# A float32 encoder layer on one core: only the weights' lower halves are stored, and the upper halves are rounded anew in each tile

**Trace summary.** The page is one execution under the profiler, slowest core; times in us unless marked ns, Lnnn a source line. Parts: engine busy times, 40 slices in busy tenths (PEclk is TensorE's granted clock), DMA queues, the critical chain, the costliest instruction groups (busy, mean ns, idle before and its releaser), DMA issues.

```text
span 2828.9 us, 32937 instructions
## 1 busy us (share of the span) xinstructions
PE 2814.2 (99%) x12994; PEld 2350.1 (83%) x12994; DVE 1546.9 (55%) x3002; ACT 734.8 (26%) x1005; POOL 139.1 (5%) x63
## 2 busy tenths in 40 slices
PE   9999999999999999999999999999999999999998
PEld 7888888888888888888888888888888888888887
DVE  6895777756377345553347734555334772455521
ACT  5333344433122112221112201222112220222200
POOL 3003400024000000000000000000000000000000
PEclk9999999999999999999999999999999999999999
DMA  8667988898744555556564455555656435555555
GB/s 305 235 236 268 317 284 288 292 322 318 244 149 164 180 215 191 194 194 233 208 224 148 164 193 209 193 193 193 235 211 215 153 142 211 204 193 194 193 208 177
DMA packets 125227, 614.57 MB, mean 217 GB/s; under 512 B 13841, under 2 KB 17937, under 8 KB 77457
## 3 DMA queue, kind: packets, MB, share of 16 engines
q1 hardware_dynamic: 125073, 612.47, 61.3%
HBM read 474.00 MB, written 138.41 MB: 216 GB/s over the span
## 4 chain that ended last, share of the span: by engine, by line
PE 94%; DVE 2%; DMA 1%; SPq 0%; ACT 0%; issue 0%; POOL 0%; POOLq 0%; DVEq 0%
PE bank L1161 27%; PE bank L1162 27%; PE bank L1168 27%; PE bank L1226 2%; PE bank L1228 2%; PE bank L1227 2%; PE bank L1241 1%; DMA w_split<-w_both 1%; PE bank L1335 1%; PE bank L1358 1%; PE bank L1352 1%; PE bank L1363 1%; PE bank L1356 1%; PE bank L1177 0%; PE bank L1174 0%; PE bank L1175 0%
## 5 line engine op out<-in xcount | busy, mean ns | idle before, releaser
L1161 PE MATMUL bank<-h_hi,w_both 128*128 128x512 f32 x2400 | 939.4, 391 | 0.5 <-ACT sig_nf L599 0.5
L1162 PE MATMUL bank<-h_lo,w_both 128*128 128x512 f32 x2400 | 934.5, 389 | 0.0
L1168 PE MATMUL bank<-h_hi,w_both 128*128 128x512 f32 x2400 | 593.4, 389 | 0.0
L1168 PEld LDWEIGHTS bank<-h_hi,w_both 128*128 128x128 f32 x2400 | 450.5, 188 | 93.5
L1161 PEld LDWEIGHTS bank<-h_hi,w_both 128*128 128x128 f32 x2400 | 450.6, 188 | 93.3 <-ACT sig_nf L599 0.9
L1162 PEld LDWEIGHTS bank<-h_lo,w_both 128*128 128x128 f32 x2400 | 450.7, 188 | 92.7
L1051 DVE TENSOR_TENSOR z<-bank,rms_inv 128x512 f32<-128x512 f32 x176 | 121.8, 692 | 338.6 <-PE bank L1168 338.3
L1064 DVE SCALAR_TENSOR_TENSOR conv<-z,params,conv 128x512 f32<-128x512 f32 x352 | 263.5, 750 | 6.2
L1162 PE MATMUL bank<-g_lo,w_both 128*128 128x512 f32 x682 | 265.3, 389 | 0.0
L1161 PE MATMUL bank<-g_hi,w_both 128*128 128x512 f32 x682 | 265.3, 389 | 0.0
L488 ACT ACTIVATE w_both<-raw 128x1024 fp32r<-128x1024 f32 x122 | 129.4, 1060 | 343.4 <-PE bank L1168 285.4
(11 more groups left out here) (259 smaller groups left out, 3163.7 us busy)
## 6 DMA issues: line engine op xcount, KB each, us to landing
w_both<-w_split SPq DMA_DIRECT2D x372, 1024.0 KB, 4.8
w_split<-w_both SPq DMA_DIRECT2D x248, 512.0 KB, 5.7
raw<-w_units SPq DMA_DIRECT2D x123, 512.0 KB, 5.3
x_in<-x_t SPq DMA_DIRECT2D x32, 256.0 KB, 5.6
res<-x_t SPq DMA_DIRECT2D x32, 256.0 KB, 5.1
out<-res SPq DMA_DIRECT2D x24, 256.0 KB, 6.9
out<-res SPq DMA_DIRECT2D x16, 128.0 KB, 1.9
raw<-w_units SPq DMA_DIRECT2D x2, 256.0 KB, 4.2
```

Source lines behind the costliest of these rows:

```text
L1161: pe.matmul(dst, w_hi[slot][:, off + k, :], rhs_hi(k), start=first and k == 0, stop=False)
L1162: pe.matmul(dst, w_hi[slot][:, off + k, :], rhs_lo(k), start=False, stop=False)
L1168: mm = pe.matmul(dst, w_lo[slot][:, off + k, :], rhs_hi(k), start=False, stop=last and k == n - 1)
```

**Starting point.**

- time, median of 3: 2831.51 us
- profiled execution: its own time, its span: 2830.65 us, 2828.9 us
- granted TensorE clock: 0.998
- busy: TensorE, VectorE, ScalarE, GpSimd: 2814.2, 1546.9, 734.8, 139.1 us
- HBM read, written: 474.00 MB, 138.41 MB
- traffic between 350 and 700 us, and between 1800 and 2200 us: 300 and 206 GB/s

**Task.**

```python
h = rmsnorm(x, mix_norm)
u, v, q, f, i, og, gates = split(h @ w_in)
a = gmlp(gelu(u), gelu(v))                    # 128-position blocks, 4 heads
b = hgrn2(q, f, i, og)                        # gated linear recurrence, 4 heads
y = sigmoid(gate_a) * (a @ w_br_gm) + sigmoid(gate_b) * (b @ w_br_hg)
x = x + y @ w_out
z = rmsnorm(x, ffn_norm) @ w_up               # 1024 -> 2 * 2816, then a causal conv of width 3
gate, val = split(conv(z))
x = x + (silu(gate) * val) @ w_down
out = rmsnorm(x, final_norm)
```

**Patch.** The stores of the upper halves and the tensor `w_split` are gone; a tensor `w_lower` of half the size holds the lower halves. In tiles 1 to 3 the load queue fetches the lower half of a unit and, two units ahead, the raw unit; ScalarE rounds the raw unit into the upper half, for unit n + 2 after unit n is done, as in tile 0. The ring has two slots each of upper, lower and raw; the very last unit uses a third slot in `h_hi`, which is free by then. A lower half is asked for when the unit two before it is done.

```diff
-    w_both = [place(f"w_both{i}", [P, 2, KD, P], F32R, at_ring + 2 * i * UNIT) for i in range(3)]
-    w_hi, w_lo = ([w[:, n, :, :] for w in w_both] for n in range(2))
+    w_hi = [place(f"w_hi{i}", [P, KD, P], F32R, at_ring + i * UNIT)[:, :, :] for i in range(2)]
+    w_lo = [place(f"w_lo{i}", [P, KD, P], F32R, at_ring + (2 + i) * UNIT)[:, :, :] for i in range(2)]
     raw = [place(f"raw{i}", [P, KD, P], F32, at_ring + (4 + i) * UNIT) for i in range(2)]
...
-    w_split = nc.dram_tensor("w_split", (UNITS, P, 2, KD, P), F32R, kind="Internal").ap()
+    w_lower = nc.dram_tensor("w_lower", (UNITS, P, KD, P), F32R, kind="Internal").ap()
     def slot_of(t, u):
-        return u % 2 if t == 0 else (t * UNITS + u - UNITS + 2) % 3
+        return 2 if (t, u) == (NT - 1, UNITS - 1) else u % 2
+    for n, w in enumerate((w_hi, w_lo)):
+        w.append(h_hi[:, 2 * n:2 * n + 2, :].rearrange("p a (b q) -> p (a b) q", q=P))
     def weights_here(pe, t, u, lo):
-        if t:
-            pe.wait_ge(both_in[slot_of(t, u)], 16 * turn_of(t, u))
-        else:
+        if t == 0:
             pe.wait_ge(lo_made if lo else hi_made, u + 1)
+            return
+        pe.wait_ge(hi_made, t * UNITS + u + 1)
+        if lo:
+            slot = slot_of(t, u)
+            pe.wait_ge(lo_in[slot], 16 * ((t - 1) * (UNITS // 2) + u // 2 + 1 if slot < 2 else 1))
...
         def first_tile(u):
             s = u % 2
-            sp.wait_ge(hi_made, u + 1)
-            sp.dma_start(w_split[u, :, 0, :, :].bitcast(F32), w_hi[s].bitcast(F32)).then_inc(hi_out[s], 16)
             sp.wait_ge(lo_made, u + 1)
-            if u + 2 < UNITS:
-                load_raw(u + 2)
-            sp.dma_start(w_split[u, :, 1, :, :].bitcast(F32), w_lo[s].bitcast(F32)).then_inc(lo_out[s], 16)
+            load_raw(u + 2)
+            sp.dma_start(w_lower[u].bitcast(F32), w_lo[s].bitcast(F32)).then_inc(lo_out[s], 16)
         def later_tile(t, u):
-            g, s = t * UNITS + u - UNITS, slot_of(t, u)
-            if g == 0:
-                sp.wait_ge(lo_made, UNITS)
-            else:
-                sp.wait_ge(unit_done, UNITS + g - 2)
...
-            sp.dma_start(w_both[s][:, :, :, :].bitcast(F32), w_split[u].bitcast(F32)).then_inc(both_in[s], 16)
+            n, s = t * UNITS + u, u % 2
+            sp.wait_ge(unit_done, n - 1 if n + 1 < NT * UNITS else n - 2)
             if t == 1:
+                sp.wait_ge(lo_out[s], 16 * (u // 2 + 1))
+                if u < 2:
+                    sp.wait_ge(lo_out[s], 16 * (UNITS // 2))
+            sp.dma_start(w_lo[slot_of(t, u)].bitcast(F32), w_lower[u].bitcast(F32)).then_inc(lo_in[slot_of(t, u)], 16)
+            if n + 2 < NT * UNITS:
+                sp.wait_ge(hi_made, n + 1)
+                load_raw(n + 2)
...
         def unit_behind(t, u, i=0):
-            u += i
-            act.wait_ge(unit_done, t * UNITS + u + 1)
-            if t or u + 2 >= UNITS:
-                return
-            slot = u % 2
-            act.wait_ge(raw_in[slot], 16 * (u // 2 + 2))
-            act.wait_ge(hi_out[slot], 16 * (u // 2 + 1))
-            act.activation(w_hi[slot], raw[slot][:, :, :], ACT.Copy).then_inc(hi_made, 1)
+            n = t * UNITS + u + i
+            act.wait_ge(unit_done, n + 1)
+            upper(n + 2)
+        def upper(n):
+            if n < NT * UNITS:
+                act.wait_ge(raw_in[n % 2], 16 * (n // 2 + 1))
+                act.activation(w_hi[slot_of(*divmod(n, UNITS))], raw[n % 2][:, :, :], ACT.Copy).then_inc(hi_made, 1)
...
                     if (t, p, j) == (NT - 1, KD // 2 - 1, 1):
+                        upper(NT * UNITS - 1)
                         continue
...
-                if not t:
-                    weights_here(pe, t, u, True)
+                weights_here(pe, t, u, True)
                 for k in range(n):
                     mm = pe.matmul(dst, w_lo[slot][:, off + k, :], rhs_hi(k), start=False, stop=last and k == n - 1)
```

More of the change, by code:

```diff
@@ L269, in build @@
     raw_in = [sem("raw_in0"), sem("raw_in1")]
-    hi_out = [sem("hi_out0"), sem("hi_out1")]
     lo_out = [sem("lo_out0"), sem("lo_out1")]
-    both_in = [sem("both_in0"), sem("both_in1"), sem("both_in2")]
+    lo_in = [sem("lo_in0"), sem("lo_in1"), sem("last_lo_in")]
     hi_made, lo_made, unit_done = sem("hi_made"), sem("lo_made"), sem("unit_done")
@@ L337, in level_out @@
         return bank[b][:, half * TT // 2:(half + 1) * TT // 2]
-    w_split = nc.dram_tensor("w_split", (UNITS, P, 2, KD, P), F32R, kind="Internal").ap()
+    w_lower = nc.dram_tensor("w_lower", (UNITS, P, KD, P), F32R, kind="Internal").ap()
     def slot_of(t, u):
-        return u % 2 if t == 0 else (t * UNITS + u - UNITS + 2) % 3
-    def turn_of(t, u):
-        return (t * UNITS + u - UNITS) // 3 + 1
+        return 2 if (t, u) == (NT - 1, UNITS - 1) else u % 2
+    for n, w in enumerate((w_hi, w_lo)):
+        w.append(h_hi[:, 2 * n:2 * n + 2, :].rearrange("p a (b q) -> p (a b) q", q=P))
     def weights_here(pe, t, u, lo):
-        if t:
-            pe.wait_ge(both_in[slot_of(t, u)], 16 * turn_of(t, u))
-        else:
+        if t == 0:
             pe.wait_ge(lo_made if lo else hi_made, u + 1)
+            return
[3 more added lines that the diff above has]
+            pe.wait_ge(lo_in[slot], 16 * ((t - 1) * (UNITS // 2) + u // 2 + 1 if slot < 2 else 1))
     block = nc.Block()
@@ L360, in _, with load_raw @@
     def _(sp):
-        def load_raw(u):
+        def load_raw(n):
+            u = n % UNITS
             src = w_units[(u + KD // 2) % KD if u < U_HEAD else u]
-            if u == 0:
+            if n == 0:
                 sp.dma_start(raw[0][:, 0:NC, :], src[:, 0:NC, :]).then_inc(half_unit_in, 16)
@@ L372, in first_tile @@
             s = u % 2
-            sp.wait_ge(hi_made, u + 1)
-            sp.dma_start(w_split[u, :, 0, :, :].bitcast(F32), w_hi[s].bitcast(F32)).then_inc(hi_out[s], 16)
             sp.wait_ge(lo_made, u + 1)
-            if u + 2 < UNITS:
-                load_raw(u + 2)
-            sp.dma_start(w_split[u, :, 1, :, :].bitcast(F32), w_lo[s].bitcast(F32)).then_inc(lo_out[s], 16)
+            load_raw(u + 2)
+            sp.dma_start(w_lower[u].bitcast(F32), w_lo[s].bitcast(F32)).then_inc(lo_out[s], 16)
         def later_tile(t, u):
-            g, s = t * UNITS + u - UNITS, slot_of(t, u)
-            if g == 0:
-                sp.wait_ge(lo_made, UNITS)
-            else:
-                sp.wait_ge(unit_done, UNITS + g - 2)
-            if 0 < g < 3:
-                for out_of in (hi_out, lo_out):
-                    sp.wait_ge(out_of[s], 16 * (UNITS // 2))
-            if t == 1:
-                for out_of in (hi_out, lo_out):
-                    sp.wait_ge(out_of[u % 2], 16 * (u // 2 + 1))
-            sp.dma_start(w_both[s][:, :, :, :].bitcast(F32), w_split[u].bitcast(F32)).then_inc(both_in[s], 16)
+            n, s = t * UNITS + u, u % 2
+            sp.wait_ge(unit_done, n - 1 if n + 1 < NT * UNITS else n - 2)
+            if t == 1:
+                sp.wait_ge(lo_out[s], 16 * (u // 2 + 1))
[5 more added lines that the diff above has]
+                load_raw(n + 2)
         def load_x(tile, c):
```

**Effect.** Change in run time: +0.24%.

The changed kernel took 2837.71 us (median of 11 runs, 2835.89 to 2841.57) against 2830.83 us before in the same session (2829.24 to 2832.06). The ratio is 1.0024 with a 95% interval of 1.0016 to 1.0032: slower by a quarter of a per cent, a small effect that is clear of the measurement's spread. The span of the profiled execution went from 2828.9 to 2834.6 us, 5.7 us, where the medians are 6.9 us apart. The two slowest executions of the changed kernel, 2840.68 and 2841.57 us, had a mean granted TensorE clock of 0.997, the other nine 0.998 or 0.999.

A forecast was written before the change was run, and what follows sets the result against it. The prediction took TensorE to bound the kernel almost everywhere. Its terms, -1.4 - 1 + 1.5 and about 1.5 us for small waits in the token units, came to no change, near 2832 us, range 2827 to 2843.

The forecast's parts named there:

- Nothing counts unless a unit comes late: Almost everywhere: TensorE is the bound, so DMA removed or ScalarE work added matters only if a 5.4 us unit is late.
- The 372 added roundings stall nothing: Tiles 1 to 3: 372 more ScalarE roundings of 1.06 us, 394 us in all, expected to cause no stall.
- The lower half just fits in the token units: Token units: lower half needed 5.4 us after its request, 512 KB alone estimated to take between 3 and 4 us.
- The 1.5 us set down for this: Token units: about 1.5 us added to the forecast for small waits.
- the strongest way to slower: Tiles 1 to 3: 24 token units each wait 0.6 us for lower halves, giving 2846 us; slower by over 0.2%: 0.27.
- Saving 1.4 us at the end of tile 0: End of the first tile: the store and reload round trip goes, and with it TensorE's wait of 1.4 us.
- About 1 us from the stores left out in tile 0: Elsewhere in the first tile: little left to win from the removed stores, perhaps 1 us.
- 1 to 2 us in the tail: Tail: the half-width unit lasts about 2.8 us, so the last but one lower half comes some 1 to 2 us late.

**Why the time came out in the range, and what the prediction missed.**

The forecast was no change, 2832 us, in a range of 2827 to 2843. The time was 2837.7 us, in the range, but slower by 0.24%; slower by over 0.2% had been given a chance of 0.27, and within 0.2% one of 0.65. That the range holds it is partly luck: its upper part was meant for lower halves that land late, and those cost nothing but 0.7 us in the tail. The main cause of the measured outcome, 6.0 us lost by TensorE, is the residual's loads, which the forecast did not look at. They are issued in the same load queue as the weights, at fixed steps of it. The change made that queue run 6.5 us later against TensorE, where 4.6 us would have been covered, and left their place in it. With the loads put one step earlier in the changed kernel, and nothing else changed, the time was 2829.80 us, the ratio to the kernel before 0.9998 (0.9989 to 1.0006). With the loads put one step later in the kernel before, it became slower by a ratio of 1.0010 (1.0001 to 1.0019), with a stall of the same kind at the same place, 3.75 us in all.

- **"Nothing counts unless a unit comes late": the step that failed.** It is true of weights, but a unit is also held up when its bank is not emptied. TensorE stalled 5.0 us for VectorE's residual add, in three waits of up to 1.8 us, and lost 6.0 us there in all, worked out from the starts of the matmuls. The forecast weighed the smaller look-ahead, three units to two, for the lower halves alone; it applies to everything that the queue issues behind them.
- **The 372 added roundings stall nothing: right for ScalarE, not for the load queue.** ScalarE went from 735 to 1097 us busy, and with the residual loads early enough no time was lost in tiles 1 to 3. But the queue's next raw load waits for a rounding, and that is 1.1 us of the 6.5 us above. ScalarE's slack is not large, though: with each rounding done twice the kernel took 2850.2 us, and TensorE began to wait at the end of each of a tile's four heads.
- **The lower half just fits in the token units, the first eight of a tile, which need it one unit after it is asked for: right, with room.** It landed in 3.3 us (3 to 4 had been estimated), and no token unit waited for it. The 1.5 us set down for this, and the strongest way to slower, 2846 us by such waits, did not occur.
- **Saving 1.4 us at the end of tile 0, where TensorE had waited for the first reload: wrong.** That wait was replaced by one of 1.2 us for the first rounding of tile 1, which ends at 716.6 us; the unit starts at 716.8 us. What was saved is 0.2 us.
- **About 1 us from the stores left out in tile 0: right**, 1.1 us between 68 and 108 us, in the first head, of which 0.9 us is left at the tile's end.
- **1 to 2 us in the tail, where the last but one lower half comes late: mis-sized.** It took 3.3 us from its request and held TensorE for 0.6 us; 0.7 us was lost.

The measured pieces are -0.9 in tile 0, +6.0 at the output projection and +0.7 in the tail, 5.8 us, against 5.7 us between the two spans. The 1.2 us by which the medians are further apart are not in these two traces, and their cause stays open.

The busy share does not show the loss: TensorE was busy 2814.2 us before and 2815.2 us after, 99% of the span in both, while the span grew by 5.7 us. Only the rest of the span, 14.7 us before and 19.4 us after, does. The Trainium skill, Perfetto Trace Analysis, section Identifying the Most-Contended Engine, warns that the matmul busy share is a poor measure of how close a kernel is to its best, because pipelined instructions look smaller in a trace, and offers the busy share of the weight loads instead, beside the share of peak arithmetic. This case agrees that the matmul share tells little, but the weight loads, busy for 2350.1 us before and 2351.1 us after, tell the two kernels apart no better.

**What to carry to other kernels.**

When a change alters how far ahead a queue runs, list everything issued in that queue, not only the loads that the change is about, and for each recompute when it is asked for against when it is needed. A small transfer with a fixed place in someone else's schedule moves with it. To find such a loss, subtract the start times of the same instructions in the two traces: three steps at one place show the loss in its full size of 6.0 us, where the table of waits shows 5.0 us. Doubling a suspected cost is no clean test of it where slack is short, because the second helping may be the first to reach another path: with each rounding done twice, 7.3 us were lost at the ends of the heads, where the single one cost nothing.

**What the runs showed of the hardware that was not expected.**

With each rounding done twice, TensorE's granted clock fell in the middle of the kernel. The windows of that run (stretch, length, then busy time of TensorE, its weight loads, VectorE, ScalarE and GpSimd, granted clock, DMA share, GB/s), right behind the stall at the output projection of tile 2:

```profile
1734.00:1740.00 6.00, 5.77 (x18) 4.62 (x19) 4.33 (x8) 4.20 (x6) 0.00 (x0) 0.72 0.32 124
1740.00:1750.00 10.00, 10.00 (x45) 8.27 (x45) 3.89 (x7) 6.10 (x8) 0.00 (x0) 1.00 0.42 159
```

In those 6 us the mean granted clock was 0.72 of 2.4 GHz, so part of them ran at 1.2 GHz, the lower of its two levels. TensorE had just waited 2.0 us for the residual add. It started 18 matmuls in the 6 us, where at full clock it started 45 in 10 us. Seven matmuls in a row started 0.43 us apart instead of 0.23, so 1.4 us was lost beyond the stall, and as much again in tile 3, after a wait of 2.0 us too. In tile 1 of that run, after a wait of 1.8 us, and in the profiled execution of the changed kernel, whose waits at this place were at most 1.8 us, the granted clock stayed at 1.00. The one of this run's five executions whose mean granted clock was 0.999 took 2847.23 us; the other four, at 0.997, took 2850.0 to 2851.8 us. Both falls came right behind the two longest stalls at this place; that the stall brings the fall about is argued from this order, and no run tests it. If it does, a short stall costs more than its own length. Whether the same happened in the two executions of the changed kernel with a mean clock of 0.997 and some 3 to 4 us over its median is not shown, as no trace of them is at hand.
